# A transformer trunk on one core: seven-product units for chunks 2 to 9 of each feed-forward, and one more adding transfer a unit

## The chip, the cores and the metric

The kernel runs on one core of a Trainium2 chip. The metric is the device time of one execution in microseconds (us). Before the change it is 559.46 us, the median of 3 runs (559.43 to 559.73).

Five engines take part, each with its own queue of instructions that it works off in order: TensorE (PE, matmuls; PEld is its weight load), VectorE (DVE), ScalarE (ACT), GpSimd (POOL) and SyncE (SP, which here only issues transfers). They meet only at semaphores: an instruction waits until a counter has reached a value, and another instruction adds to it when it is done.

## The reference

Two pre-norm layers on a sequence of 256 tokens and 1024 features, all in float32. Each layer has a mixer (pooling and differential attention in layer 0, a convolution and block attention in layer 1) and then a feed-forward of width 2816. The change touches the feed-forward only:

```python
h = h + mix
hn = rms_norm(h, norm_ffn_g[layer])
h = h + (jax.nn.silu(hn @ ffn_w_gate[layer]) * (hn @ ffn_w_up[layer])) @ ffn_w_down[layer]
```

## The kernel before

**Numbers.** To keep float32 accuracy each operand of a product is split in two parts: hi (the value rounded to the format fp32r, written by ACT) and lo (the value minus hi, written by DVE). A product is then three matmuls: hi by hi, hi by lo, lo by hi. So each weight slab that arrives in `raw` (128 x 2048 numbers, 1 MB, two transfers of 512 KB) costs one ACT copy into `w_hi` (`split_hi`, L632) and after it one DVE subtraction into `w_lo` (`split_lo`, L1120). There are 5 raw slots, a sixth (`spare`) during the feed-forward once the input forms are split, and 6 slots for hi and lo. A raw slot is free for the next load when its lo part is done.

**Chunks.** The 2816 columns of gate and up are 11 chunks of 256, numbered 0 to 10. Chunks 0 and 1 run by themselves at the start, while the norm of the second half of the tokens is still being made. For every chunk a down slab follows: 24 matmuls of 512 columns that add its contribution to the output, kept in banks 0 to 3.

**Plain chunks.** `chunk` (chunks 2 and 5 of each layer) and the last chunk, 10, take two up slabs. PE does four quarters per chunk; a quarter is 8 matmuls of 512 columns (L2277) and 8 of 256 (L2282).

**Seven-product units.** `seven(a)` does chunks a and a+1 together, by Strassen's scheme in Winograd's form: two token halves by two halves of the features by two chunks are a product of 2 x 2 blocks, made with seven block products in place of eight. One block product (`product`) is 12 matmuls of 512 columns: 8 that need the hi part of the slab (L2323, L2324) and then 4 that need its lo part (L2328). Of the inputs, four sums (`forms`) are made once a layer (`make_forms`) and split. Of the weights, each unit needs three products with blocks as they are (b11, b21, b22) and four with block sums (t3, t2, t1, t4). The four weight blocks lie in raw slots x, y, z and e. t3 is y with a second block added by a 1 MB transfer that adds in its destination, issued by POOL (`add_third`, L605). t2, t1 and t4 are made by DVE in place, one after another (`block_add` m = 0, 1, 2, L1682, 2048 columns each). Each of the seven is then split by ACT and DVE as a slab of its own.

**The order of a unit on PE** is b11, t3, t2, down slab of the chunk before, t1, b21, b22, t4, down slab of chunk a+1. The halves of the result are copied out of the banks by ACT (`seven_copy`), added by DVE (`seven_add` 0 to 2, L1690), put through silu by ACT (`seven_silu`), multiplied by DVE (`seven_gate` 0 to 3, L1697), turned by PE (`turn` 0 to 3, transposes, L2289), and split again by ACT (`seven_hi`) and DVE (`seven_act_lo`, L1705). turn 1 follows t4 on PE and needs gate 1; the first half of the down slab needs act_lo 0, its second half act_lo 1; the down slab of the chunk before needs act_lo 3 of the unit before.

**What sets the order.** All queues are written out by hand. `places()` sets the order of slabs and the slot of each. `next_hi(n)` on ACT and `next_lo(n)` on DVE take the next n slabs of that order; between them the calls above stand at fixed places. Before the change the units are at 3, 6 and 8 in both layers.

Of the kernel before, what the change touches and what calls it, by code (L numbers as in the profile page):

```python
# [64 lines left out]
SEVEN_AT = ((3, 6, 8), (3, 6, 8))  # L65
WHOLE = [("block", l, a + 1, 1) for l in range(2) for a in SEVEN_AT[l]]
# [14 lines left out]
def places():  # L81
# [4 lines left out]
    units = 0  # L86
# [24 lines left out]
    for l in range(2):  # L111
# [7 lines left out]
        for i in range(NCH):  # L119
            if i in SEVEN_AT[l]:  # L120
                if i == SEVEN_AT[l][0]:
                    freed[SPARE] = (len(preps) + 1, spare + [("forms", l + 1)])
                x, x_made = load(("block", l, i, 0))
                y, y_made = load(("block", l, i + 1, 0))
# [12 lines left out]
                prepare(("b21", l, i), e, e_made)  # L137
                prepare(("b22", l, i), z, z_made)
                free(z)
                free(e, ("sum", 3 * units + 3))  # L140
# [4 lines left out]
                units += 1  # L145
# [23 lines left out]
def trunk(nc, x, x_cols, norm_mix_g, norm_ffn_g, norm_final_g, params_in, slabs, out):  # L169
# [45 lines left out]
    with ctx:  # L215
# [127 lines left out]
        third_added = sem("third_added")  # L343
        low_copied = sem("low_copied")
# [142 lines left out]
        def _(sp):  # L487
            def load(n):

                key, r, free = loads[n]  # L490
                for what, count in free or ():
                    sp.wait_ge({"lo": lo_ready, "forms": forms_ready, "sum": block_sum}[what], count)
# [77 lines left out]
        def _(pool):  # L570
# [35 lines left out]

            for n, (kind, a, b) in enumerate(POWS):
# [8 lines left out]
                if (kind, a, b) in (("norm", 1, 1), ("norm", 3, 1)):  # L616
                    for unit in SEVEN_AT[a // 2]:
                        add_third(a // 2, unit)


        @block.scalar
        def _(act):
# [257 lines left out]
            def ffn_act(l):  # L880
# [58 lines left out]

                ahead = [f + 8]  # L940

                def next_hi(n=1):

                    for _ in range(n):
                        r, made = preps[ahead[0]]
                        if made is None:
                            act.wait_ge(*sum_of_prep[ahead[0]])
                            act.wait_ge(slab_used, ahead[0] - SLOTS + 1)
                            A(w_hi[:, slot(ahead[0]), :], raw_of(r), ACT.Copy).then_inc(hi_ready, 1)  # L949
# [1551 lines left out]
```

## Time and profile before

| | |
|---|---|
| median of 3 runs | 559.46 us |
| profiled execution, first to last instruction (span) | 557.6 us |
| runs above that span (lowest to highest) | 1.8 to 2.1 us |
| PE busy | 551.2 us, 99% |
| DVE busy | 467.6 us, 84% |
| ACT busy | 341.3 us, 61% |
| DMA | 111.95 MB, mean 201 GB/s |

Times in rows are us from the start of the span. A row of the timeline is start, duration, engine, line, operation, output and input, then the idle time before it and what ended it. Durations of instructions in a row overlap a little: of two equal DVE splits back to back, the second starts 2.20 us after the first, though each is shown as 2.29. The trace has a few per cent of the matmuls missing.

### The profile page before, as it was taken

How to read it: one execution, taken by the hardware profiler on the slowest of the kernel's cores; microseconds unless marked ns; L12 is line 12 of the kernel's file. 1: busy time of each engine (PE TensorE's matmuls, PEld its weight loads, DVE VectorE, ACT ScalarE, POOL GpSimd, SP SyncE). 2: the span in 40 equal slices, each digit the busy share in tenths (PEclk: the TensorE clock that was granted, in tenths of full speed). 3: DMA queues.
4: the chain of work that ended last, by engine and by line, in shares of the span. 5: the costliest groups of instructions: out<-in, count | busy, mean ns of one | idle time of the engine just before them, and what ended most of it. 6: DMA issues, size and time to landing. Idle time of an engine off the chain costs nothing.

```text
span 557.6 us, 7496 instructions
## 1 busy us (share of the span) xinstructions
PE 551.2 (99%) x2877; PEld 468.8 (84%) x2877; DVE 467.6 (84%) x562; ACT 341.3 (61%) x471; POOL 20.4 (4%) x60
## 2 busy tenths in 40 slices
PE   9999999999999999999999999999999999999996
PEld 8899988888888888888888888888888888888885
DVE  5779996788996997997798998977889889979875
ACT  6778664756664773666566366647387557656724
POOL 1200001000000000000000000000000000000000
PEclk9999999999999999999999999999999999999999
DMA  8995544474379259277469422444916790773502
GB/s 300 409 401 199 185 150 152 150 216 163 121 277 336 97 182 343 78 285 290 148 253 366 168 75 76 156 147 158 306 64 224 287 320 21 222 286 143 197 1 75
DMA packets 31429, 111.95 MB, mean 201 GB/s; under 512 B 3489, under 2 KB 4641, under 8 KB 30625
## 3 DMA queue, kind: packets, MB, share of 16 engines
q1 hardware_dynamic: 30384, 105.04, 50.2%
q0 software_dynamic: 864, 6.29, 5.8%
q8 instruction: 23, 0.38, 0.3%
q10 hardware_dynamic: 144, 0.14, 0.1%
q14 instruction: 14, 0.11, 0.1%
HBM read 110.40 MB, written 1.05 MB: 200 GB/s over the span
## 4 chain that ended last, share of the span: by engine, by line
PE 99%; DVE 0%; DVEq 0%; issue 0%; ACT 0%; ACTq 0%
PE bank L1834 16%; PE bank L1832 16%; PE bank L1833 16%; PE bank L2277 8%; PE bank L2324 7%; PE bank L2328 7%; PE bank L2323 7%; PE bank L2282 4%; PE bank L1943 4%; PE bank L1946 2%; PE bank L1896 1%; PE bank L1893 1%; PE bank L1889 1%; PE bank L1915 1%; PE bank L2289 1%; PE bank L2035 1%
## 5 line engine op out<-in xcount | busy, mean ns | idle before, releaser
L1120 DVE TENSOR_TENSOR w_lo<-raw,w_hi 128x2048 fp32r<-128x2048 f32 (+2 forms) x98 | 217.2, 2232 | 18.2 <-ACT w_hi L632 16.7
L632 ACT ACTIVATE w_hi<-raw 128x2048 fp32r<-128x2048 f32 (+2 forms) x81 | 149.5, 1861 | 11.4 <-PE bank L1834 7.4
L1832 PE MATMUL bank<-w_lo,yT_hi 128*128 128x512 f32 (+1 forms) x242 | 96.5, 399 | 0.0
L1834 PE MATMUL bank<-w_hi,yT_lo 128*128 128x512 f32 (+1 forms) x242 | 94.1, 389 | 0.0
L1833 PE MATMUL bank<-w_hi,yT_hi 128*128 128x512 f32 (+1 forms) x242 | 94.0, 388 | 0.0
L1834 PEld LDWEIGHTS bank<-w_hi,yT_lo 128*128 128x128 f32 x242 | 45.4, 188 | 9.6
L1832 PEld LDWEIGHTS bank<-w_lo,yT_hi 128*128 128x128 f32 x242 | 45.5, 188 | 8.4 <-DVE yT_lo L1335 0.2
L1833 PEld LDWEIGHTS bank<-w_hi,yT_hi 128*128 128x128 f32 x242 | 45.6, 188 | 8.2
L2277 PE MATMUL bank<-xT,w_hi 128*128 128x512 f32 x192 | 48.5, 394 | 0.0
L949 ACT ACTIVATE w_hi<-raw 128x2048 fp32r<-128x2048 f32 x24 | 45.8, 1910 | 2.9 <-DMA raw<-in_slabs 2.6
L1832 PE MATMUL bank<-w_lo,xT 128*128 128x512 f32 (+1 forms) x112 | 42.8, 382 | 0.0
L1834 PE MATMUL bank<-w_hi,xT 128*128 128x512 f32 (+1 forms) x112 | 42.1, 376 | 0.0
L1833 PE MATMUL bank<-w_hi,xT 128*128 128x512 f32 (+1 forms) x112 | 42.0, 375 | 0.0
L2277 PEld LDWEIGHTS bank<-xT,w_hi 128*128 128x128 f32 x192 | 34.7, 189 | 6.4
L2323 PE MATMUL bank<-w_hi,forms_hi 128*128 128x512 f32 x96 | 37.5, 391 | 0.0
L2324 PE MATMUL bank<-w_hi,forms_lo 128*128 128x512 f32 x96 | 37.4, 390 | 0.0
L1682 DVE TENSOR_TENSOR raw<-raw 128x2048 f32<-128x2048 f32 x14 | 32.0, 2289 | 0.7
L2323 PE MATMUL bank<-w_hi,xT 128*128 128x512 f32 x72 | 28.6, 397 | 0.0
L2324 PE MATMUL bank<-w_hi,xT 128*128 128x512 f32 x72 | 28.1, 390 | 0.0
L2282 PEld LDWEIGHTS bank<-xT,w_lo 128*128 128x128 f32 x192 | 26.2, 190 | 1.9
L1832 PE MATMUL bank<-xT,w_hi 128*128 128x256 f32 x96 | 27.6, 287 | 0.0
L1834 PE MATMUL bank<-xT,w_lo 128*128 128x256 f32 x96 | 27.2, 283 | 0.0
(247 smaller groups left out, 973.3 us busy)
## 6 DMA issues: line engine op xcount, KB each, us to landing
raw<-in_slabs SPq DMA_DIRECT2D x170, 512.0 KB, 4.8
spare<-in_slabs SPq DMA_DIRECT2D x16, 512.0 KB, 7.0
raw<-in_slabs POOLq DMA_DIRECT2D x6, 1024.0 KB, 9.7
raw<-in_slabs SPq DMA_DIRECT2D x5, 256.0 KB, 4.3
h<-in_x SPq DMA_DIRECT2D x2, 512.0 KB, 7.1
early<-in_norm_ffn_g SPq DMA_DIRECT2D x2, 512.0 KB, 10.1
raw<-in_slabs SPq DMA_DIRECT2D x6, 128.0 KB, 4.6
h<-in_x_cols SPq DMA_DIRECT2D x1, 512.0 KB, 5.5
```

The source lines that it names most:

```text
L632: A(w_hi[:, s % SLOTS, c], raw_of(r, c), ACT.Copy).then_inc(hi_ready, 1)
L949: A(w_hi[:, slot(ahead[0]), :], raw_of(r), ACT.Copy).then_inc(hi_ready, 1)
L1120: V.tensor_tensor(w_lo[:, s % SLOTS, c], raw_of(preps[s][0], c), w_hi[:, s % SLOTS, c].bitcast(F32), ALU.subtract).then_inc(lo_ready, 1)
L1682: V.tensor_tensor(o, p, q, ALU.add if m else ALU.subtract).then_inc(block_sum, 1)
L1832: T.matmul(o, st_hi, mv_lo, start=first, stop=False, skip_group_check=onto)
L1833: T.matmul(o, st_hi, mv_hi, start=False, stop=False, skip_group_check=onto)
L1834: return T.matmul(o, st_lo, mv_hi, start=False, stop=last, skip_group_check=onto)
L2277: T.matmul(bank[:, b + m, :], hi, xT[:, k, :, :, :], start=k == 0, stop=False)
L2282: last = T.matmul(bank[:, b + m, 0:SEQ], lo, xT_hi[:, :, k, :], start=False, stop=k == KC - 1)
L2323: T.matmul(bank[:, b, :], hi[:, k, :], w1, start=not onto and k == 0, stop=False, skip_group_check=onto)
L2324: T.matmul(bank[:, b, :], lo[:, k, :], w1, start=False, stop=False, skip_group_check=onto)
L2328: last = T.matmul(bank[:, b, :], hi[:, k, :], w2, start=False, stop=k == n - 1, skip_group_check=onto)
```

## The change

Units stand at 2, 4, 6 and 8, so that each layer has four in place of three, one right behind another; `chunk` is gone. The raw block x of a unit gets its second addition (t4) by a second adding transfer of 1 MB (`add_fourth`, on POOL) that waits for t2's split and for the second DVE sum; DVE makes two sums a unit in place of three. The forms of the input are made and split while PE does chunks 0 and 1. On PE only the waits ahead of the first unit's b11 and t3 differ.

```diff
-SEVEN_AT = ((3, 6, 8), (3, 6, 8))
-WHOLE = [("block", l, a + 1, 1) for l in range(2) for a in SEVEN_AT[l]]
+SEVEN_AT = ((2, 4, 6, 8), (2, 4, 6, 8))
+WHOLE = [("block", l, a + b, 1) for l in range(2) for a in SEVEN_AT[l] for b in range(2)]
...
-        SUMS = ("t2", "t1", "t4")
+        SUMS = ("t2", "t1")
...
+                sum_of_prep[place["t4", l, a]] = (fourth_added, 16 * seven_no(l, a) + 16)
...
+            def add_fourth(l, a):
+
+                x = place["raw", l, a][0][0]
+                n = [key for key, _, _ in loads].index(("block", l, a, 1))
+                pool.wait_ge(lo_ready, place["t2", l, a] + 1)
+                pool.wait_ge(block_sum, len(SUMS) * seven_no(l, a) + 2)
+                nc.gpsimd.dma_start(raw_of(x), piece(n, 0, SLAB), accum_op=ALU.add).then_inc(fourth_added, 16)
...
                     for unit in SEVEN_AT[a // 2]:
                         add_third(a // 2, unit)
+                        add_fourth(a // 2, unit)
...
-                split_his(f + 5)
-                silu(0, 1, 0)
-                split_his(f + 6, f + 7)
-                at_hi_evac(1, 1, 1, 0)
-                silu(1, 1, 1)
-                at_hi_evac(2, 0, 0, 1)
-                at_hi_evac(3, 1, 1, 1)
...
+                ahead = [f + 5]
...
+                next_hi(2)
+                silu(0, 1, 0)
+                at_hi_evac(1, 1, 1, 0)
+                act.wait_ge(forms_made, l + 1)
+                A(forms_hi[:, :, :, :], forms[:, :, :, :], ACT.Copy).then_inc(forms_hi_ready, 1)
+                silu(1, 1, 1)
+                at_hi_evac(2, 0, 0, 1)
+                next_hi(2)
+                at_hi_evac(3, 1, 1, 1)
...
                 def seven(a):
 
-                    if a - 2 in SEVEN_AT[l]:
+                    follows, leads = a - 2 in SEVEN_AT[l], a + 2 in SEVEN_AT[l]
+                    if follows:
                         next_hi()
-                        seven_copy(a, 0)
+                    seven_copy(a, 0)
+                    if follows:
                         seven_hi(a - 2, 3)
-                        seven_copy(a, 1)
-                        next_hi(4)
-                        seven_copy(a, 2)
-                        seven_silu(a, 0)
...
+                    next_hi()
+                    seven_copy(a, 1)
+                    next_hi(2)
+                    seven_copy(a, 2)
+                    seven_silu(a, 0)
+                    next_hi(2)
                     seven_silu(a, 1)
+                    seven_hi(a, 0)
                     seven_silu(a, 2)
-                    seven_hi(a, 0)
+                    next_hi()
                     seven_hi(a, 1)
                     seven_hi(a, 2)
...
                 at_lo_evac(0, 0, 0, 0)
+                make_forms()
                 split_los(f + 5)
                 activate(2, 0)
-                split_los(f + 6, f + 7)
                 at_lo_evac(1, 1, 1, 0)
+                block_add(SEVEN_AT[l][0], 0)
+                split_los(f + 6)
                 activate(3, 1)
                 at_lo_evac(2, 0, 0, 1)
-                make_forms()
+                split_forms()
+                block_add(SEVEN_AT[l][0], 1)
+                split_los(f + 7)
                 at_lo_evac(3, 1, 1, 1)
...
                     next_lo()
                     if follows:
                         seven_act_lo(a - 2, 3)
-                        block_add(a, 1)
-                        block_add(a, 2)
-                        next_lo()
...
+                    next_lo(3)
+                    seven_add(a, 0)
+                    seven_gate(a, 0)
                     next_lo(2)
...
                     seven_add(a, 1)
                     seven_gate(a, 1)
+                    seven_act_lo(a, 0)
                     seven_gate(a, 2)
-                    seven_act_lo(a, 0)
+                    next_lo()
                     seven_act_lo(a, 1)
                     if leads:
                         block_add(a + 2, 0)
-                    seven_act_lo(a, 2)
-                    seven_add(a, 2)
-                    if leads:
+                        seven_act_lo(a, 2)
+                        seven_add(a, 2)
                         next_lo()
                         seven_gate(a, 3)
+                        block_add(a + 2, 1)
                         next_lo()
                         return
...
                     if d == a - 1:
-                        pe.wait_ge(summed, sum_no(l, 2 * a - 2))
+                        pe.wait_ge(act_ready, U + 2 * a - 1)
                         product("b11", a, 4, *a11)
                         pe.wait_ge(forms_ready, l + 1)
-                        pe.wait_ge(summed, sum_no(l, 2 * a - 1))
+                        pe.wait_ge(at_lo, U + 2 * a - 1)
```

**ACT between the copies of a unit.** Before, in unit 8 of layer 0 (`work<-bank` and `early<-bank` of 512 columns are the copies of b11 or t1 and of t2, `early<-work` is silu 0, `w_hi` the hi parts of slabs):

```order
L982 ACTIVATE early<-bank 128x512 [waits slab_used]
L949 ACTIVATE w_hi<-raw 128x2048 [waits slab_used,block_sum]
L632 ACTIVATE w_hi<-raw 128x2048 [waits slab_used,raw_loaded1]
L632 ACTIVATE w_hi<-spare 128x2048 [waits slab_used,raw_loaded5]
L949 ACTIVATE w_hi<-raw 128x2048 [waits slab_used,block_sum]
L982 ACTIVATE work<-bank 128x512 [waits act_ready,slab_used]
L992 ACTIVATE early<-work 128x256 [waits seven_added]
```

Now, in unit 4 of layer 0:

```order
L971 ACTIVATE early<-bank 128x512 [waits slab_used]
L641 ACTIVATE w_hi<-raw 128x2048 [waits slab_used,raw_loaded4]
L641 ACTIVATE w_hi<-raw 128x2048 [waits slab_used,raw_loaded0]
L971 ACTIVATE work<-bank 128x512 [waits act_ready,slab_used]
L981 ACTIVATE early<-work 128x256 [waits seven_added]
L929 ACTIVATE w_hi<-raw 128x2048 [waits slab_used,fourth_added]
L641 ACTIVATE w_hi<-spare 128x2048 [waits slab_used,raw_loaded5]
L981 ACTIVATE early<-bank 128x256 [waits slab_used]
L988 ACTIVATE yT_hi<-bank 128x256 [waits act_t]
L981 ACTIVATE early<-work 128x256 [waits act_ready,seven_added]
L641 ACTIVATE w_hi<-raw 128x2048 [waits slab_used,raw_loaded1]
L988 ACTIVATE yT_hi<-bank 128x256 [waits act_t] x2
```

The hi part of t4 (the second L949 before, L929 with `fourth_added` now) stood ahead of the copy of t1; now it stands behind that copy and behind silu 0. The hi part of the next unit's b11 (`raw_loaded1`) stands behind silu 2 and ahead of the hi parts of turns 1 and 2.

**DVE from add 0 to act_lo 3.** Before, from unit 6 into unit 8 of layer 0 (`L1690` are the adds, `L1697` the gates, `L1705` the act_lo, `L1682` the block sums, `w_lo` the lo parts of slabs):

```order
L1690 TENSOR_TENSOR work<-bank,work 128x512 [waits seven_copied,slab_used]
L1120 TENSOR_TENSOR w_lo<-raw,w_hi 128x2048 [waits hi_ready]
L1697 TENSOR_TENSOR work<-early,work 128x256 [waits silu_done]
L1690 TENSOR_TENSOR work<-bank,work 128x512 [waits slab_used]
L1697 TENSOR_TENSOR work<-early,bank 128x256 [waits silu_done]
L1697 TENSOR_TENSOR work<-early,work 128x256 [waits silu_done]
L1705 TENSOR_TENSOR yT_lo<-bank,yT_hi 128x256 [waits at_hi] x2
L1682 TENSOR_TENSOR raw<-raw 128x2048 [waits third_added,lo_ready,raw_loaded0]
L1705 TENSOR_TENSOR yT_lo<-bank,yT_hi 128x256 [waits at_hi]
L1690 TENSOR_TENSOR early<-bank,early 128x512 [waits slab_used]
L1120 TENSOR_TENSOR w_lo<-raw,w_hi 128x2048 [waits hi_ready]
L1697 TENSOR_TENSOR early<-early 128x256 [waits silu_done]
```

and then two splits (t2 and down of 8's predecessor) and act_lo 3. Now, from unit 4 into unit 6:

```order
L1630 TENSOR_TENSOR work<-bank,work 128x512 [waits seven_copied,slab_used]
L1637 TENSOR_TENSOR work<-early,work 128x256 [waits silu_done]
L1088 TENSOR_TENSOR w_lo<-raw,w_hi 128x2048 [waits hi_ready]
L1088 TENSOR_TENSOR w_lo<-spare,w_hi 128x2048 [waits hi_ready]
L1630 TENSOR_TENSOR work<-bank,work 128x512 [waits slab_used]
L1637 TENSOR_TENSOR work<-early,bank 128x256 [waits silu_done]
L1645 TENSOR_TENSOR yT_lo<-bank,yT_hi 128x256 [waits at_hi]
L1637 TENSOR_TENSOR work<-early,work 128x256 [waits silu_done]
L1088 TENSOR_TENSOR w_lo<-raw,w_hi 128x2048 [waits hi_ready]
L1645 TENSOR_TENSOR yT_lo<-bank,yT_hi 128x256 [waits at_hi]
L1552 TENSOR_TENSOR raw<-raw 128x2048 [waits third_added,lo_ready,raw_loaded2]
L1645 TENSOR_TENSOR yT_lo<-bank,yT_hi 128x256 [waits at_hi]
```

followed by add 2, the split of t3, gate 3, the second block sum, the splits of t2 and of the down slab, and act_lo 3. Between add 0 and act_lo 3 there were four splits and one block sum; now there are six splits and two block sums.

## Rows read from the trace of the kernel before

**Rows 1.** The page, section 1: busy us, share, instructions.

```profile
PE 551.2 (99%) x2877; PEld 468.8 (84%) x2877; DVE 467.6 (84%) x562; ACT 341.3 (61%) x471; POOL 20.4 (4%) x60
```

**Rows 2.** The page, section 4: the chain that ended last, by engine.

```profile
PE 99%; DVE 0%; DVEq 0%; issue 0%; ACT 0%; ACTq 0%
```

**Rows 3.** Waits of PE over the whole span: total us, times, longest.

```profile
PE bank L1828 <- DVE probT L1802: 1.0, 1, 1.0
```

**Rows 4.** PE timeline, two quarters of plain chunk 5 of layer 0.

```profile
182.14 2.00 PE L2277 MATMUL bank<-xT,w_hi 128*128 128x512 f32 x8
184.93 2.00 PE L2277 MATMUL bank<-xT,w_hi 128*128 128x512 f32 x8
```

**Rows 5.** PE timeline, units 6 and 8 of layer 0.

```profile
209.51 0.39 PE L2323 MATMUL bank<-w_hi,xT 128*128 128x512 f32 x1
...
223.88 0.39 PE L2323 MATMUL bank<-w_hi,xT 128*128 128x512 f32 x1
...
232.28 0.39 PE L1832 MATMUL bank<-w_lo,yT_hi 128*128 128x512 f32 x1
...
240.44 0.39 PE L2323 MATMUL bank<-w_hi,xT 128*128 128x512 f32 x1
...
243.16 0.39 PE L2323 MATMUL bank<-w_hi,forms_hi 128*128 128x512 f32 x1
...
248.86 0.38 PE L2289 MATMUL bank<-ident,work 128*128 128x128 f32 x2
...
252.08 1.98 PE L2277 MATMUL bank<-xT,w_hi 128*128 128x512 f32 x8
```

**Rows 6.** DVE timeline, units 6 and 8 of layer 0.

```profile
210.41 0.69 DVE L1690 TENSOR_TENSOR work<-bank,work 128x512 f32<-128x512 f32 x1 [0.32 <-ACT work L982]
...
219.11 2.28 DVE L1682 TENSOR_TENSOR raw<-raw 128x2048 f32<-128x2048 f32 x1
...
241.52 0.69 DVE L1690 TENSOR_TENSOR work<-bank,work 128x512 f32<-128x512 f32 x1
242.12 2.28 DVE L1120 TENSOR_TENSOR w_lo<-raw,w_hi 128x2048 fp32r<-128x2048 f32 x1
244.32 0.42 DVE L1697 TENSOR_TENSOR work<-early,work 128x256 f32<-128x256 f32 x1
...
247.46 0.41 DVE L1697 TENSOR_TENSOR work<-early,bank 128x256 f32<-128x256 f32 x1
247.79 0.42 DVE L1705 TENSOR_TENSOR yT_lo<-bank,yT_hi 128x256 fp32r<-128x256 f32 x1
```

**Rows 7.** ACT timeline, unit 8 of layer 0.

```profile
238.38 1.90 ACT L949 ACTIVATE w_hi<-raw 128x2048 fp32r<-128x2048 f32 x1
240.64 0.60 ACT L982 ACTIVATE work<-bank 128x512 f32<-128x512 f32 x1 [0.35 <-PE bank L2328]
242.24 0.42 ACT L992 ACTIVATE early<-work 128x256 f32<-128x256 f32 x1 [1.01 <-DVE work L1690]
242.57 3.71 ACT L632 ACTIVATE w_hi<-raw 128x2048 fp32r<-128x2048 f32 x2
```

**Rows 8.** Issue line of the adding transfers, L605, over the whole span.

```profile
DMA to landing us min/median/max: 8.9/9.7/10.1
```

**Rows 9.** Busy us by engine, granted clock, DMA share and GB/s, 2 us stretch.

```profile
119.00:121.00 2.00, 2.00 (x10) 1.68 (x9) 1.20 (x1) 2.00 (x2) 0.79 (x1) 1.00 1.12 358
```

**Rows 10.** DVE and PE timeline, end of chunks 0 and 1 of layer 0.

```profile
114.46 2.28 DVE L1120 TENSOR_TENSOR w_lo<-raw,w_hi 128x2048 fp32r<-128x2048 f32 x1
...
125.21 1.22 DVE L1557 TENSOR_TENSOR spare<-xT 128x1024 f32<-128x1024 f32 x1
...
128.64 0.69 DVE L1563 TENSOR_TENSOR spare<-spare 128x512 f32<-128x512 f32 x1
```

**Rows 11.** PE timeline, second half of the down slab of chunk 0.

```profile
126.07 0.39 PE L1832 MATMUL bank<-w_lo,yT_hi 128*128 128x512 f32 x1
```

More of the change, by code:

```diff
@@ L137, in places @@
                 prepare(("b21", l, i), e, e_made)
+                free(e)
                 prepare(("b22", l, i), z, z_made)
                 free(z)
-                free(e, ("sum", 3 * units + 3))
                 prepare(("t4", l, i), x, None)
@@ L491, in load @@
                 for what, count in free or ():
-                    sp.wait_ge({"lo": lo_ready, "forms": forms_ready, "sum": block_sum}[what], count)
+                    sp.wait_ge({"lo": lo_ready, "forms": forms_ready}[what], count)
                 for b in range(2):
@@ L1036, in seven @@
                     seven_hi(a, 2)
[L1037 to L1038 removed]
+                    next_hi()
                     seven_silu(a, 3)
                     next_hi()
[L1041 to L1043 removed]
+                    if not leads:
                         seven_hi(a, 3)
[L1046 to L1050 removed]
+                for a in SEVEN_AT[l]:
+                    seven(a)
@@ L1563, in make_forms, with split_forms, block_add @@
                     V.tensor_tensor(a12, a12, a22, ALU.add).then_inc(forms_made, 1)
+                def split_forms():
+                    dve.wait_ge(forms_hi_ready, l + 1)
+                    V.tensor_tensor(forms_lo[:, :, :, :], forms[:, :, :, :], forms_hi[:, :, :, :].bitcast(F32),
+                                    ALU.subtract).then_inc(forms_ready, 1)
+                def block_add(a, m):
+                    raws = place["raw", l, a]
+                    r, made = raws[0] if m == 0 else raws[2]
+                    dve.wait_ge(raw_loaded[r], made)
+                    dve.wait_ge(lo_ready, place[("b11", "t3")[m], l, a] + 1)
+                    if m == 0:
+                        dve.wait_ge(third_added, 16 * seven_no(l, a) + 16)
+                    else:
+                        dve.wait_ge(block_sum, len(SUMS) * seven_no(l, a) + m)
+                    x, y, z, _ = (raw_of(r) for r, _ in raws)
+                    o, p, q = ((x, x, y), (y, z, x))[m]
+                    V.tensor_tensor(o, p, q, ALU.add if m else ALU.subtract).then_inc(block_sum, 1)
                 f = ffn0[l]
@@ L1762, in seven @@
                     seven_act_lo(a, 3)
-                for i in range(2, NCH - 1):
-                    if i in SEVEN_AT[l]:
-                        seven(i)
-                    elif not in_seven(l, i):
-                        chunk(i, half_of_acts(l, i))
+                for a in SEVEN_AT[l]:
+                    seven(a)
                 last = NCH - 1
@@ L2367, in seven @@
                         down(b, 2 * a + 1, down_slab(l, b), 1, half_of_acts(l, b))
-                for i in range(2, e):
-                    if i in SEVEN_AT[l]:
-                        seven(i)
-                    elif not in_seven(l, i):
-                        chunk(i, (0,) if l == 0 and i == e - 1 else (0, 1))
+                for a in SEVEN_AT[l]:
+                    seven(a)
                 def final_by_tiles(half):
```

168 lines of the change are left out of this document (16 added, 152 removed).

## The prediction

> **What bounds the kernel now.** I read the page's busy shares first: PE is at 99%, DVE at 84%, ACT at 61% [rows 1]. The chain of waits that ended last is 99% PE [rows 2], and PE's own list of waits has a single entry, 1.0 us, before the first matmul [rows 3]. So every microsecond of PE work that goes is a microsecond gained, as long as no wait appears on PE, and everything else must be judged by whether it is in time for PE. DVE is the engine to watch: it has 16% to spare on average, but the change takes away the plain chunks, which are its easy stretches.
>
> **PE work removed.** Per layer two plain chunks become one unit. A quarter of a plain chunk takes 184.93 - 182.14 = 2.79 us [rows 4], so the up part of two chunks, eight quarters, takes 22.3. A product takes 243.16 - 240.44 = 2.72 [rows 5], seven take 19.0. The transposes: from 223.88 to 252.08 unit 8 does seven products, one down slab and a half of another (10 times 2.72) and four turns, 28.20 in all [rows 5], so four turns cost 1.0. The down slabs stay. Saved: 22.3 - 19.0 - 1.0 = 2.3 a layer, 4.6 in all. With no new wait the span would be 557.6 - 4.6 = 553.0. The runs lie 1.9 above the profiled span (559.46 against 557.6), which I take as constant: 554.9.
>
> **Work added elsewhere.** Per layer DVE and ACT get three more slab splits (seven up slabs in place of four), and DVE has eight block sums in place of nine. For a unit in the middle of the row I count on DVE 9 splits and 2 sums at 2.20 us from start to start (242.12 to 244.32; a sum lasts as long as a split), 3 adds at 0.60 (241.52 to 242.12), 8 short ones at 0.33 (247.46 to 247.79) [rows 6]: 24.2 + 1.8 + 2.7 = 28.7. PE needs 240.44 - 209.51 = 30.93 for the unit [rows 5]. By sums alone DVE has 2.2 us to spare in each. But sums aren't the question: DVE's first add must wait for t1's product, and what is queued behind it is due at fixed points of PE's order. So I walk one unit, with T = the moment PE goes from t1 to b21.
>
> **The walk, part 1: until turn 1.** Before, T was 209.51 in unit 6 and add 0 came at 210.41, which waited for ACT's copy [rows 5, 6]: T+0.90. Silu 0 on ACT starts 0.72 after the add (241.52 to 242.24) and ACT goes on 0.33 later (242.57) [rows 6, 7]: T+1.95. In the old order the hi part of t4 was made at 238.38, ahead of the copy of t1 at 240.64 [rows 7]; now it is queued behind silu 0. It takes 1.9: T+3.86. DVE, which has only gate 0 to do meanwhile, waits for it some 1.4 us, then splits t4 and the down slab, 4.4: T+8.29. Add 1 0.60, gate 1 0.42: done at T+9.31. PE wants it for turn 1 at 248.86 - 240.44 = T+8.42 [rows 5]; in the old order gate 1 began at T+7.02 (247.46) [rows 6]. PE waits 0.9. Behind gate 1 comes act_lo 0 (T+9.22 to 9.64), for which the down slab waits 0.2 more: a delay of 1.1 so far. What queues behind the waiting turn on PE is everything, since PE's queue is in order.
>
> **Part 2: until the second half of the down slab.** Silu 2 follows add 1 at T+9.01. Only then does ACT make the hi part of the next b11: T+9.34 to 11.25. DVE waits for it again, splits until T+13.48, and act_lo 1 ends at T+13.90. PE, which began the down slab at T+9.64, is through its first half and turn 2 after 252.08 - 248.86 = 3.22 less the 0.14 of turn 1, at T+12.72 [rows 5]. It waits 1.2. The next unit starts at T+13.90+2.72 = T+16.62; undisturbed it would be 223.88 - 209.51 = 14.37 [rows 5]. So the wait inside a unit is 2.25.
>
> **Part 3: across into the next unit.** From T+13.81 DVE does a block sum (2.20), act_lo 2 (0.33), add 2 (0.60), the split of t3 (2.20), gate 3 (0.33), the second block sum (2.20), the splits of t2 and of the down slab (4.40), and act_lo 3, which ends at T+26.50. PE wants that for the down slab 232.28 - 223.88 = 8.40 after the unit's start [rows 5], at T+25.02. It waits 1.5. t2's lo part, done at T+24.0, is just in time. After it 5.44 of down slab and 2.72 of t1 lead to the next T, 34.66 after the last one instead of 30.93: 3.7 us a unit. Since DVE then stands before add 0 with its splits done (about 2.6 us early), neither lead nor lag is carried on; each unit pays the same.
>
> **Part 4: the start.** The forms move ahead of b11's split on DVE. They take 125.21 to 129.33 (128.64 + 0.69), 4.1 us, and start where b11's split did, at 114.46 [rows 10]. Behind them: split, activate, lo part, block sum, split of t3, activate (2.20 + 0.33 + 0.33 + 2.20 + 2.20 + 0.33), and the lo part of turn 2 ends at 126.6. PE wants it at 126.07 [rows 11]: 0.55 a layer. b11, t3 and t2 of unit 2 are then in time (lo parts at 120.8, 125.9 and 133.2; PE needs them at 131.3, 134.1 and 136.8). The plain chunks 2 and 5 that are gone cost no wait beyond this.
>
> **The second adding transfer.** Its issue waits for t2's split, T+24.0, that is 10.7 before the next T. Landing took 8.9 to 10.1 [rows 8], also in a stretch in which the DMA engines moved 358 GB/s [rows 9]; so it is in at T-0.6 at the latest and ACT wants it at T+1.95. A margin of 2.5: I take no cost as the value and as the lower end, since a sooner landing releases no one. The upper end is in the rivals. It replaces a DVE sum of 2.28 (219.11) [rows 6], which is in the count above.
>
> **The sum.** Per layer 3 crossings with 3.73 and the last unit with 2.25: 13.4; with the start 0.55: 14.0. Two layers: 28.0. Span 557.6 - 4.6 + 28.0 = 581.0, and with 1.9 around it 582.9. I forecast 583, slower by 4.2%. Against this walk: hand-overs to PE are taken as instant, since PE never waits in this trace; at 0.1 each, three in each of eight units, they would add 2.4. And the walk could be a little pessimistic where two durations overlap; the queues' own order, on which it stands, is not in doubt.
>
> **Rivals.** (a) The slack covers all: nothing new waits on PE, 554.9. For it: the count of 28.7 against 30.93, and that PE waits nowhere now though unit 8 already follows unit 6 directly. Against: in that pair ACT had t4's hi part two steps earlier, and gate 1, which ended at 247.87, still had only 1.0 to spare. It decides by one thing: whether DVE's chain from T to gate 1 is under 8.42 and that to act_lo 3 under 22.77. (b) Only the waits inside the unit are real, while DVE makes up the block sums before act_lo 3 is due: 8 times 2.25 and 1.1, so 554.9 + 19.1 = 574. For it speaks that part 3 rests on the longest run of unbroken DVE work (15 us); against it, that nothing in that run can be shortened. (c) The adding transfers come late: with two a unit and six plain loads beside them a landing could take 15 us, and t4 would come 2.4 after ACT wants it, each unit: 8 times 2.4 more, 602. Against it: 8.9 to 10.1 with busy DMA engines. The Trainium skill (page "SBUF — State Buffer", section "SBUF: two separate sides") says that descriptors of a transfer issued by GpSimd are written by GpSimd itself, which is locked out while DVE runs an instruction in a two-port mode. By that rule a landing may be put off by up to one DVE instruction, 2.29 us, which would leave 0.2 of the margin and change nothing; six landings within 1.2 us of each other beside a DVE busy 84% of the time don't show it.
>
> **Chances and range.** My forecast with its own range of 578 to 588: 0.78. (a) 0.10, (b) 0.06, (c) 0.06. The range for 8 in 10 reaches to (b) and a bit past the upper end of the hand-overs: 574 to 589. This kernel's runs differ by 0.05%, and about 0.2% (1.1 us) can be told from no change. Faster 0.10 (nearly all of (a)), same 0.02, slower 0.88.
>
> **What would show it.** In the changed profile PE has waits of about 1 us for gate 1 and act_lo 0, of about 1.2 for act_lo 1, eight of each, and of about 1.5 for act_lo 3, six. DVE waits about 1.4 us for ACT's hi part of t4 and again for that of the next b11. T to T is 34.7 in the middle of the row. PE's busy time falls below 96%, the granted clock stays at 1.00. The forecast is wrong if PE shows no waits for DVE inside the units, or if the wait that ends last there is the adding transfer.

## The result and the profile after

The changed kernel takes 585.11 us (median of 4 runs, 584.4 to 585.19), the kernel before 559.6 beside it: ratio 1.0452, 95% interval 1.0438 to 1.0466. The forecast was 583, with a range of 574 to 589. The profiled execution has a span of 583.2, 25.6 more than before, and a granted clock of 0.999.

The page's busy shares and its chain, of the kernel after (against [rows 1, 2]):

```profile
PE 554.2 (95%) x2802; PEld 460.2 (79%) x2805; DVE 474.8 (81%) x564; ACT 349.8 (60%) x475; POOL 29.0 (5%) x70
...
DVE 14%; PE 12%; ACT 3%; issue 1%; DVEq 0%; ACTq 0%
```

PE is no longer the whole chain. The shares of this row add up to 30%: the profile follows the chain back through that much of the span only, against 99% before. In run e6 below, the same order of a unit with another start, it is followed almost to the end, and there it goes back and forth between the engines:

```profile
PE 67%; DVE 25%; ACT 6%; issue 1%; DVEq 0%; ACTq 0%
```

PE's waits for DVE that are new, of matmuls and of weight loads (us in all, times, longest; before there was one wait of 1.0, which is still there [rows 3]):

```profile
PE bank L1745 <- DVE yT_lo L1645: 13.8, 13, 1.2
PE bank L2202 <- DVE work L1637: 6.3, 8, 0.8
...
PE bank L2190 <- DVE yT_lo L1645: 1.0, 1, 1.0
PE bank L1745 <- DVE yT_lo L1519: 0.7, 2, 0.3
```

```profile
PEld bank L1745 <- DVE yT_lo L1645: 19.4, 13, 1.6
PEld bank L2202 <- DVE work L1637: 9.7, 8, 1.2
PEld bank L1745 <- DVE yT_lo L1519: 1.5, 2, 0.8
PEld bank L2190 <- DVE yT_lo L1645: 1.4, 1, 1.4
```

L1637 is the gates, L1645 the lo parts of the turns (act_lo), L1519 the same in chunks 0 and 1. The matmul rows add up to 21.8, those of the weight loads in front of them to 32.0. The span is 25.6 longer though PE has less to do; with the forecast's count of that, 4.6, PE lost 30.2, an estimate. So the waits of the weight loads come nearer to what PE lost. The rows show why: matmuls follow each other 0.23 us apart but are shown as 0.39 long, so idle time counted from the end of one leaves out 0.16, and behind a wait the second matmul comes 0.34 after the first (195.24 and 195.58, below) and not 0.23.

One unit (number 4 of layer 0; T is 181.29, the next T 216.14), first PE, then DVE, then ACT. Columns are start, duration, and at the end the idle time before it with what ended it:

```profile
181.29 0.39 PE L2218 MATMUL bank<-w_hi,xT 128*128 128x512 f32 x1
...
190.65 0.44 PE L2202 MATMUL bank<-ident,work 128*128 128x128 f32 x2 [0.78 <-DVE work L1637]
...
195.24 0.51 PE L1745 MATMUL bank<-w_lo,yT_hi 128*128 128x512 f32 x1 [0.98 <-DVE yT_lo L1645]
195.58 0.39 PE L1746 MATMUL bank<-w_hi,yT_hi 128*128 128x512 f32 x1
...
207.84 0.50 PE L1745 MATMUL bank<-w_lo,yT_hi 128*128 128x512 f32 x1 [1.18 <-DVE yT_lo L1645]
...
216.14 0.39 PE L2218 MATMUL bank<-w_hi,xT 128*128 128x512 f32 x1
```

```profile
182.19 0.69 DVE L1630 TENSOR_TENSOR work<-bank,work 128x512 f32<-128x512 f32 x1 [2.64 <-ACT work L971]
...
185.18 2.29 DVE L1088 TENSOR_TENSOR w_lo<-raw,w_hi 128x2048 fp32r<-128x2048 f32 x1 [1.39 <-ACT w_hi L929]
...
190.19 0.41 DVE L1637 TENSOR_TENSOR work<-early,bank 128x256 f32<-128x256 f32 x1
190.51 0.42 DVE L1645 TENSOR_TENSOR yT_lo<-bank,yT_hi 128x256 fp32r<-128x256 f32 x1
...
192.56 2.29 DVE L1088 TENSOR_TENSOR w_lo<-raw,w_hi 128x2048 fp32r<-128x2048 f32 x1 [1.29 <-ACT w_hi L641]
194.76 0.42 DVE L1645 TENSOR_TENSOR yT_lo<-bank,yT_hi 128x256 fp32r<-128x256 f32 x1
...
207.37 0.42 DVE L1645 TENSOR_TENSOR yT_lo<-bank,yT_hi 128x256 fp32r<-128x256 f32 x1
...
217.04 0.69 DVE L1630 TENSOR_TENSOR work<-bank,work 128x512 f32<-128x512 f32 x1 [2.65 <-ACT work L971]
```

```profile
182.92 0.42 ACT L981 ACTIVATE early<-work 128x256 f32<-128x256 f32 x1 [0.83 <-DVE work L1630]
183.24 1.90 ACT L929 ACTIVATE w_hi<-raw 128x2048 fp32r<-128x2048 f32 x1
...
190.30 0.42 ACT L981 ACTIVATE early<-work 128x256 f32<-128x256 f32 x1 [1.86 <-DVE work L1630]
190.63 1.90 ACT L641 ACTIVATE w_hi<-raw 128x2048 fp32r<-128x2048 f32 x1
```

These rows show a zigzag: ACT waits for DVE's add, makes a hi part, DVE waits for that, and PE waits for the gate behind it. It happens twice in a unit: for t4 (183.24, then 185.18, then 190.65) and for the next b11 (190.63, then 192.56, then 195.24). The third wait of PE (207.84) is for act_lo 3, which DVE reaches after 15 us of work without a pause (192.56 to 207.79). DVE's own 2.64 us of idle time before add 0 cost nothing (run e4 fills 2.2 of it with work, at the same time for the kernel). From add 0 to the next add 0 it is 34.85 (251.89 - 217.04 for the next pair as well), before 241.52 - 210.41 = 31.11 [rows 6]. That distance is the yardstick below.

The transfers, as the list of issues has them (KB each, median us to landing; before, 4.8 for the plain loads of SP and 9.7 for the six adding transfers of POOL):

```profile
raw<-in_slabs SPq DMA_DIRECT2D x170, 512.0 KB, 7.6
raw<-in_slabs POOLq DMA_DIRECT2D x16, 1024.0 KB, 9.7
```

The 9.7 here mixes two kinds. The second adding transfer of a unit (`add_fourth`) lands in 8.9 us in the median (8.5 to 10.1), as forecast. The first one (`add_third`, L605) takes longer than before:

```profile
DMA to landing us min/median/max: 8.2/11.5/12.2
```

against 8.9/9.7/10.1 [rows 8].

### The profile page after: what moved, and what is told of

Read it like the earlier page. It is cut to its first block and busy times, and to the rows that moved or that the text cites. A ratio compares the mean times of both kernels' runs of the same rounds, so it can differ in the third digit from the quotient of the medians.

```text
span 583.2 us, 7377 instructions
## 1 busy us (share of the span) xinstructions
PE 554.2 (95%) x2802; PEld 460.2 (79%) x2805; DVE 474.8 (81%) x564; ACT 349.8 (60%) x475; POOL 29.0 (5%) x70
## 2 busy tenths in 40 slices
DMA packets 32867, 122.42 MB, mean 210 GB/s; under 512 B 3648, under 2 KB 4800, under 8 KB 30784
## 5 line engine op out<-in xcount | busy, mean ns | idle before, releaser
L1088 DVE TENSOR_TENSOR w_lo<-raw,w_hi 128x2048 fp32r<-128x2048 f32 (+2 forms) x104 | 230.5, 2238 | 37.4 <-ACT w_hi L641 26.2
L1745 PE MATMUL bank<-w_lo,yT_hi 128*128 128x512 f32 (+1 forms) x242 | 98.7, 408 | 14.5 <-DVE yT_lo L1645 13.8
L929 ACT ACTIVATE w_hi<-raw 128x2048 fp32r<-128x2048 f32 x32 | 61.1, 1911 | 6.0 <-DMA raw<-in_slabs 5.4
L2218 PE MATMUL bank<-w_hi,forms_hi 128*128 128x512 f32 x128 | 50.4, 394 | 0.0
L2219 PE MATMUL bank<-w_hi,forms_lo 128*128 128x512 f32 x128 | 49.9, 390 | 0.0
L2218 PE MATMUL bank<-w_hi,xT 128*128 128x512 f32 x96 | 38.3, 399 | 0.0
L2219 PE MATMUL bank<-w_hi,xT 128*128 128x512 f32 x96 | 37.5, 390 | 0.0
L971 ACT ACTIVATE work<-bank 128x512 f32<-128x512 f32 x16 | 9.4, 588 | 45.2 <-PE bank L2223 45.2
L2223 PE MATMUL bank<-w_lo,forms_hi 128*128 128x512 f32 x128 | 34.3, 389 | 0.0
L2223 PEld LDWEIGHTS bank<-w_lo,forms_hi 128*128 128x128 f32 x128 | 24.0, 188 | 5.1
L2218 PEld LDWEIGHTS bank<-w_hi,forms_hi 128*128 128x128 f32 x128 | 24.0, 188 | 4.9
L2219 PEld LDWEIGHTS bank<-w_hi,forms_lo 128*128 128x128 f32 x128 | 24.1, 188 | 4.8
```

Source lines behind the costliest of these rows:

```text
L971: A(o, bank[:, 4, :], ACT.Copy).then_inc(seven_copied, 1)
L1088: V.tensor_tensor(w_lo[:, s % SLOTS, c], raw_of(preps[s][0], c), w_hi[:, s % SLOTS, c].bitcast(F32), ALU.subtract).then_inc(lo_ready, 1)
L1745: T.matmul(o, st_hi, mv_lo, start=first, stop=False, skip_group_check=onto)
L2218: T.matmul(bank[:, b, :], hi[:, k, :], w1, start=not onto and k == 0, stop=False, skip_group_check=onto)
L2219: T.matmul(bank[:, b, :], lo[:, k, :], w1, start=False, stop=False, skip_group_check=onto)
L2223: last = T.matmul(bank[:, b, :], hi[:, k, :], w2, start=False, stop=k == n - 1, skip_group_check=onto)
```

## The experiments

Theory A is the prediction's: the time lies in the places in the queues of ACT and DVE. Theory B: the total work of DVE or of the DMA engines sets it. Theory C: the second adding transfer costs it. The ratios are to the kernel before on the same chip; "add to add" is the distance from add 0 of a unit to that of the next, lowest and highest of the six such distances in the two layers.

| run | median us | ratio, 95% interval | add to add |
|---|---|---|---|
| changed kernel | 585.1 | 1.0438 to 1.0466 | 34.84 to 34.85 |
| e1, b11's hi part earlier | 575.9 | 1.0283 to 1.0313 | 33.46 to 34.16 |
| e2, t4's hi part earlier | 575.4 | 1.0273 to 1.0303 | 33.37 to 34.38 |
| e3, both | 571.5 | 1.0194 to 1.0229 | 32.72 to 33.85 |
| e4, third sum on DVE | 585.4 | 1.0448 to 1.0479 | 34.83 to 34.87 |
| e5, second sum later | 582.2 | 1.0385 to 1.0412 | 34.26 to 34.28 |
| e6, start | 583.4 | 1.0407 to 1.0434 | 34.84 to 34.88 |
| e7, e3 + e4 | 562.8 | 1.0039 to 1.0068 | 31.99 to 32.01 |
| e8, e7 + e6, both sums later | 563.8 | 1.0061 to 1.0085 | 31.67 to 33.96 |
| e9, e7 + e6, gate 0 later | 558.4 | 0.9967 to 0.9986 | 31.43 to 31.46 |
| e10, e9, second sum later | 565.8 | 1.0097 to 1.0125 | 32.95 to 33.19 |
| e11, e9 with the transfer | 571.4 | 1.0193 to 1.0221 | 32.98 to 34.85 |
| e12, e9, add 0, gate 0 and one hi part later | 571.9 | 1.0200 to 1.0228 | 33.37 to 33.62 |

### e1: the hi part of the next b11 on ACT two places earlier

```diff
                     seven_silu(a, 0)
-                    next_hi(2)
+                    next_hi(3)
                     seven_silu(a, 1)
                     seven_hi(a, 0)
                     seven_silu(a, 2)
-                    next_hi()
                     seven_hi(a, 1)
```

> One change: ACT makes the hi part of the next unit's b11 directly behind those of t4 and the down slab, not behind silu 2. Theory A (places in the queues of ACT and DVE set the time): DVE's wait of 1.3 us for that hi part (eight of them) is gone, act_lo 1 ends about 1.3 earlier and PE's wait of 1.0 before the second half of the down slab goes, and with it what follows: T to T (from the end of t1's product to that of the next unit) falls from 34.8 to about 33.5, the whole to about 574 to 576. PE's waits for turn 1 (0.8) and for act_lo 3 (1.15) stay. Theory B (DVE's or the DMA engines' total work sets the time, the waits only show it): the wait comes back at another place and the time stays at 585. Theory C (the second adding transfer costs the time): no change, 585.

Measured 575.9, 9.2 less. DVE's waits for that kind of hi part fell from 26.2 us in 21 to 15.7 in 13, that is the eight are gone; PE's for act_lo from 13.8 in 13 to 7.2 in 6. Theory A holds, at the upper edge of its range. Add to add is as forecast in three of the six distances (33.5); in the others it is 33.96 to 34.16, and there ACT and DVE wait 0.4 to 1.0 for a late adding transfer of t3.

### e2: the hi part of t4 on ACT ahead of the copy of t1

```diff
-                    next_hi(2)
+                    next_hi(3)
                     seven_copy(a, 2)
                     seven_silu(a, 0)
-                    next_hi(2)
+                    next_hi()
```

> One change: ACT makes t4's hi part ahead of its copy of t1, where it stood in the kernel before. Theory A: DVE's wait of 1.4 us for t4's hi part is gone, gate 1 comes at about T+8.0 and PE no longer waits before turn 1 (0.8 now) and for act_lo 0; the wait of 1.0 for act_lo 1 and that of 1.15 for act_lo 3 stay. T to T about 33.5, the whole 574 to 577. If the fourth quarter of the sum, by the second adding transfer, landed later than about T-1.5, ACT would wait for it in front of its copy of t1, the copy and the add would come late, and the gain would be smaller or a loss. Theory B: no change, 585.

Measured 575.4. PE's wait for gate 1 fell from 6.3 us in 8 to 0.3 in 1. ACT now stands still for 32.7 us in 13 waits for the adding transfers (longest 4.6), which it can mostly afford: add to add is 33.37 to 33.73 in four of six places, 34.38 from unit 2 to unit 4 in layer 0 (the copy of t1 is late there by a microsecond) and 34.04 in the same place of layer 1. Theory A holds; its warning about the transfer shows mainly once a layer.

### e3: both

Its diff is that of e1 and e2 together.

> Both moves on ACT at once: t4's hi part ahead of the copy of t1, and the hi part of the next b11 between silu 0 and silu 1. Theory A: the two gains add, since the waits of DVE lie behind each other in one chain: T to T about 32.2, the whole 563 to 566; only PE's wait for act_lo 3 (1.15, six times) and the start of a layer stay. What could take it back is the other adding transfer of the unit, the one for t3: it lands up to T+13, and the block sum that needs it would then be wanted at T+11.1 and not at T+13.8; then DVE waits for the transfer, and the whole is 570 to 576. Theory B: 585, or a little less.

Measured 571.5: not the sum of the two gains (9.2 + 9.7), but the case named as what could take it back. DVE's waits in this run:

```profile
DVE work L1629 <- ACT work L971: 21.4, 8, 3.4
DVE w_lo L1087 <- ACT w_hi L641: 16.0, 13, 2.6
DVE raw L1551 <- DMA raw<-in_slabs: 6.6, 5, 1.6
```

The third row is new: the first block sum waits for the adding transfer of t3.

### e4: the third sum on DVE, the second adding transfer gone

```diff
                     next_lo(3)
+                    block_add(a, 2)
                     seven_add(a, 0)
...
-                        add_fourth(a // 2, unit)
```

> Undoes one part of the change alone, the second adding transfer: the third block sum of a unit is made by DVE as before, directly ahead of add 0, where DVE now waits 2.6 us for ACT's copy of t1. POOL moves 8 MB less, SP loads 8 slabs more the plain way. Theory A: DVE has 2.2 more work in each unit but in a stretch where it waited, and nothing else moves: 585, within 1. Theory C (the second adding transfer costs time, by its landing or by what it does to DVE's port or the loads): time comes back, 575 or less. Theory B (DVE's total work is the bound): slower by up to 8 times 2.2, 600.

Measured 585.4: no difference. DVE's wait before add 0 fell from 2.64 to 0.44, the 2.2 of the sum. So the second adding transfer cost nothing in the changed kernel, and DVE's total work does not set its time. Nor does that of the DMA engines: they move 114.03 MB in place of 122.42, since the transfer fetched a block a second time and SP's plain loads stay the same 170 (the expectation was wrong in saying that SP loads 8 slabs more). B and C both fail here. A side effect of the edit is that raw slot e comes free only after the third sum. What the transfer does is seen all the same, in this run's list of issues:

```profile
raw<-in_slabs SPq DMA_DIRECT2D x170, 512.0 KB, 4.5
raw<-in_slabs POOLq DMA_DIRECT2D x8, 1024.0 KB, 8.7
```

A plain load lands in 4.5 instead of 7.6 us, the remaining adding transfer in 8.7 instead of 11.5.

### e5: the second block sum behind act_lo 3

```diff
                         seven_act_lo(a - 2, 3)
+                        block_add(a, 1)
...
                         seven_gate(a, 3)
-                        block_add(a + 2, 1)
```

> One change: the second block sum of the next unit stands behind act_lo 3 on DVE and no longer between gate 3 and the split of t2. Theory A: PE's wait for act_lo 3 (1.15 to 1.3, six crossings) goes, since act_lo 3 ends 2.2 earlier. But the second adding transfer waits for that sum, is issued 2.4 later than now (about T-8.3) and lands at T+0.5 to T+2, where ACT wants it at T+1.95. If it is in time: 6 times 1.45 less, 576. If it is late by a microsecond in each unit: 582 or more, and ACT shows waits for the adding transfer (t4's hi part) of up to 1 us. In either case DVE's total work is the same. Theory B (DVE's total work sets the time): 585.

Measured 582.2. The number lies inside A's second case, but by luck: the cause given there, a late transfer, did not occur. The six waits for act_lo 3 are gone. In their place:

```profile
207.16 1.92 ACT L929 ACTIVATE w_hi<-raw 128x2048 fp32r<-128x2048 f32 x1 [4.69 <-DVE raw L1552]
```

```profile
204.85 2.28 DVE L1552 TENSOR_TENSOR raw<-raw 128x2048 f32<-128x2048 f32 x1
209.11 6.78 DVE L1088 TENSOR_TENSOR w_lo<-raw,w_hi 128x2048 fp32r<-128x2048 f32 x3 [1.98 <-ACT w_hi L929]
```

ACT can make t1's hi part only after that sum, and DVE, which has that slab next in its own order, waits 1.98 for it. Gate 1 then comes 1.66 late on PE instead of 0.78. No wait in this run is for the second adding transfer.

### e6: the start

```diff
-                split_los(f + 6)
                 activate(3, 1)
                 at_lo_evac(2, 0, 0, 1)
+                split_los(f + 6)
```

> One change: at a layer's start, activate 3 and the lo part of turn 2 stand ahead of the split of t3 on DVE. Theory A: PE's wait of 0.34 for that lo part (twice in the program) goes, and with it the refill of PE behind it: 0.4 to 0.6 a layer, the whole 583.9 to 584.5; nothing else moves. Theory B: the start was not what the time hangs on, 585.1.

Measured 583.4, 1.7 less, and PE's two waits for the lo part of turn 2 are gone. It is more than the expected 0.6 to 1.2. The expectation went by the matmul's wait (0.34); the weight load's (0.8, twice) comes close to what was gained.

### e7: both moves on ACT and the third sum on DVE

Its diff is that of e3 and e4, the sum one split earlier than in e4.

> Both moves on ACT, and the third sum on DVE (between the split of t1 and ... ahead of add 0, where DVE waits) in place of the second adding transfer. With the two ACT moves alone the time was 571.5, and DVE waited 1.1 us in most units for the first adding transfer, ACT 4 us for the second. If it is the load of the DMA queues that makes the first adding transfer late (two of them take turns on one queue), it lands earlier here, DVE's wait goes and the time is 563 to 566. If the first one is late because the plain load that it adds onto is late, the wait stays and the time is 570 to 572. If DVE's total work decides now (28.7 + 2.2 = 30.9 a unit, plus what it must wait for add 0), it is slower than 571.5.

Measured 562.8. From 130 us on DVE and ACT wait for no transfer any more, and the time is 8.7 less than in e3: with ACT's order mended, the second adding transfer has a price. Only PE's waits for act_lo 3 are left (4.5 in 6, longest 0.8), and the start.

### e8: e7, the start, both later sums behind act_lo 3

> All together: both moves on ACT, the third sum on DVE in place of the second adding transfer, the second and third sums right behind act_lo 3, and the start as in the run for it alone. By the queues' order alone PE waits nowhere in a unit except where DVE is saturated: DVE's work is then about 31.4 a unit with its unavoidable waits, against PE's 30.93, so about 0.5 a unit in six crossings; the whole 557 to 560, about the kernel before (559.4) or just below. If the first adding transfer still lands at T+12, the first block sum waits 1 us a unit and the time is 564 to 568. If DVE's order leaves t2's or t4's split late for PE instead, PE shows waits for DVE's splits and the time is above 568.

Measured 563.8, no better than e7 (its runs reach from 562.9 to 565.6). The waits for act_lo 3 are gone, but ACT stands 27.0 us in six waits for the sum ahead of t1's hi part, as in e5, silu 1 comes late, and PE waits 4.9 us in 6 for gate 1. A second thing is mixed in: in three of the six distances ACT also waits 2.6 to 3.1 for a plain load, and these are 32.9 to 34.0 long; the three others are 31.7. The expected 557 to 560 missed both.

### e9: e7, the start, and gate 0 behind the split of t4

```diff
                     seven_add(a, 0)
+                    next_lo()
                     seven_gate(a, 0)
-                    next_lo(2)
+                    next_lo()
```

> Both moves on ACT, the third sum on DVE in place of the second adding transfer, the start as in the run for it alone, and one new move: gate 0 on DVE stands behind the split of t4, so that DVE no longer waits 0.48 us in each unit for silu 0 on ACT. Without the start and the new move the time was 562.8, with DVE saturated from unit 4 on (32.0 from add 0 to add 0) and PE waiting 0.8 for act_lo 3. Theory A: the start gives back 1.5 and the 0.48 in each of six crossings up to 2.9: 558 to 559.5, level with the kernel before or just below it; PE's wait for act_lo 3 falls to 0.4. If gate 0 comes too late for turn 0 (wanted at about T+6, done at T+4.1) a wait for it appears. Theory B' (the 0.48 comes back as a longer wait elsewhere, DVE being bound by PE's results and not by its own queue): 561.

Measured 558.4 (10 runs, 557.9 to 558.8): faster than the kernel before by 0.14 to 0.33%, the only version that is. What PE's weight load still waits for:

```profile
PEld bank L1738 <- DVE yT_lo L1635: 3.7, 6, 0.6
```

Its unit 4 in the table of stretches (length, then busy time and instructions of PE, PEld, DVE, ACT, POOL):

```profile
177.15:208.60 31.45, 31.25 (x141) 25.39 (x141) 31.01 (x24) 21.11 (x20) 0.90 (x1) 1.00 0.70 232
```

DVE is busy 31.01 of 31.45. So DVE has next to nothing left in a unit of the row, and of the 4.6 saved on PE 1.3 are left in the time.

### e10: e9 with the second sum behind act_lo 3

```diff
                         seven_act_lo(a - 2, 3)
+                        block_add(a, 1)
                     next_lo()
                     block_add(a, 2)
...
-                        block_add(a + 2, 1)
```

> As the run with gate 0 moved, and the second block sum behind act_lo 3, the third one behind the split of t1. DVE has 30.9 of work in a unit whatever its order, PE 30.93. Theory A: act_lo 3 is in time and its wait of 0.4 goes, DVE's own queue then bounds a unit at 30.9 to 31.3: 556.5 to 558.5. Against it: ACT can make t1's hi part only behind that sum, and its two copies are then up to 2 us late; if copy 2 is late, add 0 and all behind it are, PE waits for gate 1 as it did (up to 1.8) in the run with both sums behind act_lo 3, and the time is 560 to 563.

Measured 565.8, a miss, and again e5's reason:

```profile
DVE w_lo L1078 <- ACT w_hi L920: 11.9, 6, 2.0
```

The same 2.0 in each of six crossings; DVE has no slack left in which to take it.

### e11: e9 with the second adding transfer in place of the DVE sum

> The kernel of 558.4 with one part of the change put back: the third sum again by the second adding transfer and not by DVE. It prices that part alone, once nothing else in the queues is late. Theory C' (the transfer costs nothing by itself while there is slack, but slows the plain loads beside it from 4.7 to 7.6 us in landing, which makes the first adding transfer and then a DVE sum late): the difference is that seen between the same two forms without the two other moves, 571.5 against 562.8, less what the start and gate 0 give: 568 to 570, with DVE waits for a transfer of about 6 to 8 us in all. Theory A alone (only the order in the queues counts, and DVE has 2.2 less to do in each unit): 555 to 557, faster than the kernel before.

Measured 571.4: slower than e9 by 13, though DVE has 2.2 less to do in a unit. It is level with e3, so the start and gate 0 gave nothing here. Theory C' holds against A alone, but the time lies above its 568 to 570. DVE waits 10.0 us in six for the first adding transfer, ACT 23.8 in eight for the second. The rows show a loop through the transfers. POOL, DVE and ACT of this run:

```profile
180.29 0.87 POOL L605 DMA_DIRECT2D raw<-in_slabs  x1 [10.84 <-DMA raw<-in_slabs]
202.48 0.89 POOL L613 DMA_DIRECT2D raw<-in_slabs  x1 [21.33 <-DVE w_lo L1087]
213.33 0.87 POOL L605 DMA_DIRECT2D raw<-in_slabs  x1 [9.95 <-DMA raw<-in_slabs]
```

```profile
191.90 2.29 DVE L1551 TENSOR_TENSOR raw<-raw 128x2048 f32<-128x2048 f32 x1 [1.96 <-DMA raw<-in_slabs]
```

```profile
210.85 1.92 ACT L929 ACTIVATE w_hi<-raw 128x2048 fp32r<-128x2048 f32 x1 [3.28 <-DMA raw<-in_slabs]
213.14 0.60 ACT L971 ACTIVATE work<-bank 128x512 f32<-128x512 f32 x1 [0.37 <-PE bank L2223]
```

The plain load of y is in at 180.29, and only then the adding transfer onto it can be issued; it lands 11.5 later, the first sum starts 2.0 late, t2's split and with it the issue of the second adding transfer (202.48) are late, and ACT waits 3.28 for that one in front of its copy of t1. In e9 the load of y is in at 173.44:

```profile
173.44 0.87 POOL L605 DMA_DIRECT2D raw<-in_slabs  x1 [31.45 <-DMA raw<-in_slabs]
```

There plain loads take 4.8 in the median, here 7.5. The records of this one load separate the 6.9 us. Its second half is issued at 168.92 in e9 and lands in 4.2; in e11 it is issued at 171.06, 2.1 later, behind the second adding transfer of the unit before (issued at 168.56, in flight for 9.3), and lands in 8.9, that is 4.7 later. The unit itself runs 1.8 later by then (its b21 begins at 179.00, in e9 at 177.20), which is most of the later issue. So the larger part of the 6.9 is a slower landing, beside the adding transfer.

Not shown is whether the adding or the mere bytes slow the loads: no transfer of the same size without the adding was tried. Nor is it free of the order of issue: in e11 slot e also comes free earlier, and SP's loads stand closer together.

### e12: e9 with add 0 behind the split of t4, gate 0 behind that of the down slab

Against e9, first ACT (silu 1 ahead of the second of the two hi parts), then DVE:

```diff
                     seven_silu(a, 0)
-                    next_hi(2)
+                    next_hi()
                     seven_silu(a, 1)
+                    next_hi()
...
                     next_lo(2)
+                    next_lo()
                     seven_add(a, 0)
                     next_lo()
                     seven_gate(a, 0)
-                    next_lo()
```

> As the run of 558.4, and add 0 on DVE stands behind the split of t4 (it waits 0.45 for ACT's copy of t1 in each unit otherwise), gate 0 behind the split of the down slab, and silu 1 on ACT ahead of the hi part of the next b11. DVE's unit then holds no wait: 30.9 of work against 30.93 of PE. PE's weight load waits 0.6 for act_lo 3 six times in the run of 558.4: that goes. Theory A: 554.8 to 556.5. Against it: gate 0 ends at T+5.9 and turn 0 is wanted at T+6.4, gate 1 and act_lo 0 come some 0.5 later than now with 1.1 to spare; if either is late by a few tenths, the gain is lost: 558 to 561.

Measured 571.9: 13.5 slower than e9, far outside what I gave it. I had counted the gates and forgotten the down slab's hi part, which stands behind silu 0 on ACT, which waits for add 0:

```profile
180.79 0.68 DVE L1621 TENSOR_TENSOR work<-bank,work 128x512 f32<-128x512 f32 x1
183.77 2.29 DVE L1079 TENSOR_TENSOR w_lo<-spare,w_hi 128x2048 fp32r<-128x2048 f32 x1 [2.29 <-ACT w_hi L632]
```

To save a wait of 0.45 I made one of 2.29, by the mechanism of the change under study. PE waits 11.3 us in 8 for gate 1 (longest 1.8) where e9 has none. No work is added and no transfer changed, only places in the two queues, and the whole kernel is 2.4% slower: a strong confirmation of theory A. Three steps moved together here, so their shares are not separated.

## Why the prediction was right

- **The sum.** 583 against 585.1. The mechanism and its three places in a unit are as forecast, and e1, e2 and e4 rule out the total work and the second adding transfer as its cause. Predicted were 28.0 us of waits; the span gives 30.2, if the 4.6 saved on PE is right.
- **PE work removed, 4.6.** Not seen alone. In e9 the span is 1.1 below that of before (556.5 against 557.6), though its six crossings take 31.45 in place of 30.93, 3.1 in all: 4.2 together, or 4.8 with the weight load's waits (3.7) in place of the 3.1. Both fit; neither proves it.
- **Parts 1 and 2.** Gate 1 began at T+8.90 and turn 1 at T+9.36 (forecast: gate 1 done at T+9.31), the second half of the down slab at T+13.95 (13.90). The wait of 0.2 for act_lo 0 has no row of its own. e1 takes away part 2 and e2 part 1, and they give back 9.2 and 9.7, on average 1.15 and 1.2 in each of eight units, forecast 1.2 and 1.1; single units differ, since in both runs late adding transfers took some of it back.
- **Part 3.** act_lo 3 ended at T+26.50, as forecast to the hundredth, PE waited 1.18 (matmul) and the unit took 34.85, forecast 34.66. e5 and e10 show that moving the second sum takes this wait away and puts another in its place.
- **The 2.2 us too few.** The term mis-sized is the hand-over to PE, taken as instant. Six units take 0.19 more each than forecast (1.1). DVE and ACT were on time to 0.01, so it lies behind act_lo 3: PE starts 0.05 after its end, and from there to the next T takes 8.30 (207.84 to 216.14) and not 8.16 (232.28 to 240.44 in [rows 5]), 0.11 of it the later second matmul. The first two waits of a unit don't lengthen it, because DVE waits for nothing of PE between add 0 and act_lo 3. The start cost 0.87 a layer by e6 and not 0.55 (0.6 in all). The two last units: from add 0 to the first add of chunk 10 it takes 19.81 (251.89 to 271.70 in layer 0) against 17.16 (241.52 to 258.68 before), 2.65 more and not 2.25 (0.8 in both layers, if layer 1 is like layer 0). These three add up to 2.5, a little more than what was missing. The prediction had named 2.4 for the hand-overs, as a count against its walk, and left it out of the sum.
- **The adding transfer, no cost.** Right in the order as changed (e4, the same time without it), and the margin was there. Wrong as a general price: with it in the kernel plain loads land in 7.6 and not 4.5, and the first adding transfer in 11.5 and not 8.7 (e4). I had not looked at that, since I asked only when the new transfer itself lands (forecast 8.9 to 10.1 [rows 8], measured 8.5 to 10.1). Behind a mended order, it in place of the DVE sum costs 8.7 (e3 against e7) or 13 (e11 against e9). The two-sides rule of the Trainium skill that was weighed there (page "SBUF — State Buffer", section "SBUF: two separate sides") is not tested by these runs; most of the loads that slowed down are SP's, and that rule is about transfers issued by GpSimd.
- **Rival (a)**, that slack covers all, counted 28.7 of DVE work against 30.93. e9 shows how near it was: with four moves in the queues, and 2.2 more work on DVE than in the changed kernel, the time is 558.4.

## What to carry to other kernels

A sum of work per engine says what an order could reach, not what this order takes: walk one period through each queue and ask, at every instruction that needs another engine, what stands in front of its producer. When a step is moved past a wait, all that stands behind it on the other engine moves too (e12). Between a sum on DVE and the split on DVE that needs ACT's hi part of it, there must be other work for DVE that lasts as long as the hi part takes, 1.9 us here (e5, e10). A transfer that is in time itself can still make its neighbours late, and here that cost time only in the orders in which a wait for ACT was gone (no cost in e4; some in e1 and e2, more in e3 and e11).

## What was not expected of the hardware

- Plain loads of 512 KB land later in the kernels with the second adding transfer of 1 MB a unit: in 7.4 to 7.7 us in the median (changed kernel, e1, e2, e3, e6, e11), only 5.7 in e5; without it in 4.5 to 5.3 (e4, e7 to e10, e12). The first adding transfer of a unit takes 11.3 to 11.9 with the second one in the kernel and 8.3 to 9.7 without. The mean rate on the DMA engines was only 210 GB/s in the changed kernel.
- A single adding transfer goes with slow loads too. In the feed-forwards of e9, plain loads in flight together with one take 7.4 in the median (39 loads), the others 4.4 (35). In the changed kernel only 2 of 71 are in flight without one. A long flight is more likely to meet one, so part of this difference is selection.
- PE's matmul rows understated its waits (21.8 of an estimated 30.2), the weight-load rows overstated them a little (32.0).
